# Second layer: the place of two exponentials in ScalarE's order

## What was changed

In ACT's part of an iteration the second exponential, `expo(1)`, is issued ahead of the square of Q (which the norm of Q needs) and no longer behind it. The fourth, `expo(3)`, is issued ahead of `normb(f + 2)`, the norm copy of x for the tile two ahead, and no longer behind it. The instructions themselves, their number and the waits that each carries are the same.

```diff
@@ act(), iteration(i) @@
                 e.activation(S[:, :], S[:, :], AF.Exp, scale=-1.0)._wait_ge(s_lg, p).then_inc(s_sig, 1)
+            if att:
+                expo(1)
             if full:
                 e.wait_ge(s_ss18, f)
                 e.activation(SQ[:, 0:D], P0[:, :], AF.Square)._wait_ge(s_q, f).then_inc(s_qsq, 1)
-            if att:
-                expo(1)
             if front:
...
                 rstd(f, lo, hi)
+            if att:
+                expo(3)
             if 1 <= f and f + 2 < NV:
                 normb(f + 2)
-            if att:
-                expo(3)
```

## What the kernel has to compute

```python
def b_layer(x, k, v):                     # shortened from the reference
    u = rms_norm(x, norm_g) @ w_in        # 1024 -> 2048: q and gate
    q = rms_norm(u[..., :1024], q_norm)   # per head of 64, 16 heads, 2 K/V heads
    gate = u[..., 1024:]
    s = q @ k_window - slope * dist       # own chunk of 64 and two before it
    p = softmax with a learned sink (s)
    o = p @ v_window
    return x + (o * silu(gate)) @ w_out
```

## Baseline

| what | value |
|---|---|
| median of 3 runs | 793.76 us (792.29 to 812.82) |
| the profiled execution's own time | 795.38 us |
| its span on the slowest core (core 3) | 794.3 us |
| spans of the cores | 782.4 to 794.3 us |
| granted TensorE clock of core 3, as a share of full speed | 0.909 |
| PE, DVE, ACT, POOL busy over the span | 77%, 78%, 68%, 57% |
| attention exponentials (L712) | 68, first at 498.3, last at 776.6 us, 1105 ns each |
| ACT idle ahead of them | 87.5 us, put down to the scores (PE PS L471) |
| first exponential of two tiles in a row | at 697.86 and 714.36 us |

### One profiled run, no edit

How to read it: one execution, slowest core, us unless ns; L and a number is a source line. 1 busy time by engine, 2 the same in 40 slices (tenths; PEclk the granted TensorE clock), 3 DMA queues, 4 the chain that set the end, 5 groups by cost and what they waited for, 6 DMA issues and landing times.

```text
span 794.3 us, 13762 instructions; the slowest of 8 cores (782.4 to 794.3 us)
## 1 busy us (share of the span) xinstructions
PE 611.0 (77%) x3781; PEld 324.4 (41%) x3781; DVE 618.6 (78%) x1191; ACT 543.2 (68%) x818; POOL 455.5 (57%) x446
## 2 busy tenths in 40 slices
PE   2574646676687799999987978888988888889574
PEld 0232223333343455455544433445554554545332
DVE  3476999999999999999987464567877678776843
ACT  3588968897887879696957462666665766656520
POOL 0234859787788767767665541454545545455461
PEclk9896776877789999999999799899999999999977
DMA  7974736566373527262514366765757666553321
GB/s 142 195 137 131 177 67 173 115 170 170 77 186 81 146 80 199 83 174 96 172 54 126 84 170 152 146 109 139 114 103 137 112 136 114 104 135 78 70 55 43
DMA packets 124483, 98.36 MB, mean 124 GB/s; under 512 B 102784, under 2 KB 104600, under 8 KB 124409
## 3 DMA queue, kind: packets, MB, share of 16 engines
q1 hardware_dynamic: 119225, 88.05, 45.9%
q0 software_dynamic: 5184, 9.44, 7.4%
HBM read 64.28 MB, written 18.19 MB: 104 GB/s over the span
## 4 chain that ended last, share of the span: by engine, by line
issue 26%; DVE 19%; PE 17%; ACT 17%; POOL 13%; DMA 6%; SPq 1%; DVEq 1%; ACTq 0%; POOLq 0%
PE PW L603 4%; DVE TI L1016 4%; POOL TI L1188 3%; POOL PTT L1146 3%; PE P L503 3%; POOL A L1178 3%; PE XP L572 2%; ACT PE L712 2%; DMA XS<-xt 2%; PE PG L586 2%; DVE SS L952 2%; DMA OGT<-OG 2%; DVE TI L1037 2%; ACT A L805 2%; DVE TMPO L931 2%
## 5 line engine op out<-in xcount | busy, mean ns | idle before, releaser
L1146 POOL TENSOR_TENSOR PTT<-PE,EAB 128x1024 bf16<-128x1024 f32 x68 | 145.4, 2139 | 136.9 <-ACT PE L712 134.5
L1016 DVE SCALAR_TENSOR_TENSOR TI<-XP,PVT,TI 128x384 f32<-128x384 f32 (+1 forms) x264 | 152.9, 597 | 25.9 <-ACT TI L775 24.0
L572 PE MATMUL XP<-XNT,WinX 128*128 128x387 bf16 (+1 forms) x704 | 154.9, 373 | 14.7 <-DMA XNT<-XNK 9.7
L712 ACT ACTIVATE PE<-PS,MNEG 128x1024 f32<-128x1024 f32 x68 | 75.1, 1105 | 87.5 <-PE PS L471 87.5
L1037 DVE TENSOR_TENSOR_SCAN TI<-LA,HC,TI 128x384 f32<-128x384 f32 (+1 forms) x88 | 103.1, 1172 | 11.9 <-POOL TI L1188 11.5
L572 PEld LDWEIGHTS XP<-XNT,WinX 128*128 128x128 bf16 x704 | 76.5, 110 | 78.8 <-issue 46.1
L1188 POOL TENSOR_TENSOR TI<-A,TI 128x384 f32<-128x384 f32 (+1 forms) x88 | 96.4, 1096 | 16.3 <-ACT A L805 16.0
L618 PE MATMUL GR<-XCb,WG 128*128 128x384 bf16 (+1 forms) x176 | 48.4, 361 | 69.4 <-POOL XCb L1163 35.6
L1178 POOL TENSOR_TENSOR A<-LA 128x384 f32<-128x384 f32 (+1 forms) x88 | 90.2, 1025 | 0.0
L1163 POOL CAST XCb<-TI 128x384 bf16<-128x384 f32 (+1 forms) x88 | 49.4, 562 | 64.7 <-DVE TI L1016 64.2
L1171 POOL TENSOR_TENSOR HG<-TI,SG 128x384 bf16<-128x384 f32 (+1 forms) x48 | 46.3, 966 | 63.6 <-DVE TI L1037 47.6
(11 more groups left out here) (155 smaller groups left out, 1156.5 us busy)
## 6 DMA issues: line engine op xcount, KB each, us to landing
XS<-xt SPq DMA_DIRECT2D x32, 512.0 KB, 4.7
x1d<-XR SPq DMA_DIRECT2D x18, 512.0 KB, 3.1
XR<-xt SPq DMA_DIRECT2D x17, 512.0 KB, 4.5
BST<-w_in_b SPq DMA_DIRECT2D x16, 512.0 KB, 5.8
XS<-x1d SPq DMA_DIRECT2D x9, 512.0 KB, 4.8
X<-x1d SPq DMA_DIRECT2D x9, 512.0 KB, 5.2
yp<-XS SPq DMA_DIRECT2D x8, 512.0 KB, 3.0
yp<-X SPq DMA_DIRECT2D x8, 512.0 KB, 2.9
```

The source lines that it names most:

```text
L572: ins = e.matmul(XP[s % NXP][:, 0:n + 3], WinX[:, c, kc, :], XNT[k % 2][:, kc, X0 - 3:X0 + n], start=(kc == 0), stop=(kc == NCH - 1))
L712: e.activation(PX[st % 2][:, :], PS[:, :], AF.Exp, bias=MNEG[:, 0:1])._wait_ge(s_sc, g + 1).then_inc(s_exp, 1)
L1016: e.scalar_tensor_tensor(TI[:, s % NTI, 0:n], XP[s % NXP][:, t:t + n], PVT[:, 8 * t + c:8 * t + c + 1], TI[:, s % NTI, 0:n], ALU.mult, ALU ...
L1146: e.tensor_tensor(PTT[st % 2][:, :].rearrange("p (b j q) -> p b j q", b=2, j=4), PX[st % 2][:, :].rearrange("p (b j q) -> p b j q", b=2, j=4),
```

## Timing with the edit

Faster: a run takes 1.3% less time than it did.

The kernel took 784.59 us (median of 4 runs) against 794.09 us for the kernel before in the same comparison: ratio 0.9868, 95% interval 0.9826 to 0.9911. The profiled execution has a span of 783.6 us on its slowest core (core 7), and the eight cores lie between 767.3 and 783.6 us. Medians beside a ratio are over all runs; the ratios, and the differences between medians given further down, leave out executions in which the cores of a die ran longer at a lower granted clock.

What follows compares the result with a forecast made beforehand. TensorE was taken as nearly the limit, waiting about 2 us of a 16.5 us tile. Of 0.90 + 0.59 = 1.5 us, about half arrives: 0.6 to 0.7 us in some 15 tiles, about 10 us, giving 784 us, range 776 to 793.

Steps and rivals of the forecast that it cites:

- The two terms: TensorE's two waits in a second-layer tile, for the second exponential and GpSimd's product: 0.90 + 0.59 = 1.5 us per tile.
- The first term: Second exponential starts 0.90 us earlier, ahead of Q's square; third scores and output projection move up by up to 0.9 us.
- The second term: Fourth exponential no longer stands behind the 1.06 us norm copy, removing the last values' 0.59 us wait for GpSimd's product.
- The release of VectorE: VectorE's gating product, held until GpSimd's product ends, comes free 0.9 us earlier, and with it the reduction for Q's norm.
- About half arrives: Of 1.5 us per tile about half was expected: 0.6 to 0.7 us in each of some 15 tiles, about 10 us.
- the other limit: The second half of the gate projection waits behind the held second gating product; transposed OG lands only just in time.
- The norm copy comes later, with two tiles of slack: On ScalarE the norm copy of x moves behind the fourth exponential; two tiles of slack were claimed, no cost given.
- The strongest way to the other side: VectorE's gating product held through two GpSimd products, 2.1 us more; net about 1.1 us per tile, 810 us; slower by over 2%: 0.06.

## Looking back

### Why the prediction was right, and where it was not

**The main cause.** The second exponential, issued ahead of Q's square, is what brought most of the gain. With that move alone the last 13 tile periods of the second layer took 208.2 us, with the whole change 208.8 us, before 216.9 us; in time it is 787.7 us, 1.03% below the kernel before, against 1.32% for the whole change. The third scores need the one score buffer that this exponential empties, and TensorE stood idle for it: 1.38 us a tile before, 0.47 us after, the same in all 88 tiles read in either kernel.

**The two terms, 0.90 and 0.59 us, sum 1.5 us a tile.** The sum was right as what could be had: with the load's wait taken out of the way (the square of x read a tile long loaded), the 13 periods came down to 197.3 us, that is (216.9 - 197.3) / 13 = 1.51 us a tile. The first term is seen line by line: 1.38 to 0.47 us is 0.91, and with this move alone the shortest tile fell from 16.50 to 15.59 us. The second term was credited to one move where either acts on it. It was said that the 0.59 us wait of the last values goes because the fourth exponential no longer stands behind the norm copy. With the fourth exponential alone moved that wait did go; but with the second alone moved it also fell, from 6.0 to 2.6 us (mean of the cores, over the 185 us from 530 to 715 us).

**The release of VectorE.** The prediction said that the gating product is held until GpSimd's product ends and so comes free 0.9 us earlier. The traces show it: 2.37 us before, 1.46 us after, in both cases to 0.27 to 0.29 us past the end of GpSimd's product, and 0.42 us where nothing runs on GpSimd. The Trainium skill ("SBUF — State Buffer", section "SBUF: two separate sides") calls the port pair that VectorE and GpSimd share an exclusive lock, held for a whole instruction, which an operation of VectorE with two SBUF inputs needs while GpSimd reads SBUF. This trace agrees: the gating product, which reads two SBUF tiles, is held until GpSimd's is done, while the residual sum, with one input in SBUF and one in PSUM, took 0.67 us during a GpSimd product and 0.68 us with none (kernel before).

**"About half arrives".** It did, 0.62 us a tile, and the rest was lost for the main reason that was given: the third exponential stays behind the square of x, which waits for a load. That it was half was in part luck: no line behind it said how late the load would land. After the change a tile took 14.7 to 14.9 us plus the square's wait for that load, in 83 of 88 tiles: 15.15 us where the wait was under 0.5 us, 16.53 us where it was over 1.5 us, while the kernel before took 16.59 and 16.79 us in these two classes. Two kernels show that this is a cause and not only a coincidence: with the third exponential also put ahead of that square it took 775.5 us, and with the square in its place but reading a tile long loaded 776.5 us, 9 and 8 us below the whole change. With a long wait the second gating product is held, as was said (2.25 us in a late tile), and the gate projection waits for the residual behind it, 2.9 us in 185 us where it was 0.4. For the transposed OG, named as the other limit, TensorE waited only 0.1 us in that stretch.

**What the prediction missed.** It let the third exponential keep its place behind the load and put nothing for a longer wait there; the wait grew. In the mean of the cores, in the same 185 us, the square waited 8.7 us for the load before, 10.4 us with the second exponential alone, 15.3 us with the fourth alone and 13.9 us with both. The load is issued inside the tile, behind the transposition of the last gating product, and took 4.5 to 4.8 us on average in every one of these kernels, while ScalarE stood ready for the square sooner after its issue: 3.89 us before, then 3.81, 3.57 and 3.62 us. So the fourth's move gave (216.9 - 213.5) / 13 = 0.27 us a tile alone, instead of 0.59 us; on top of the second exponential it shortened the tiles with a short wait by about 0.5 us, and gave nothing in the mean (208.8 and 207.7 us for 13 periods with it, 208.2 and 208.6 without). By medians the whole change is 2.1 and 4.0 us ahead of the second exponential alone in two comparisons, with overlapping intervals; whether the fourth's move is worth that stays open.

"The norm copy comes later, with two tiles of slack" looked at who reads the copy, and not at what is queued behind it: on SyncE the transposition of that copy and then the store of y wait for it, and the store moved about 1.1 us towards the next transposed OG and load of x. No harm from this shows in both pairs of traces: with the store 4.3 or 3.1 us ahead of that transposition, the load took 4.57 and 4.71 us in one pair of traces and 4.62 and 4.63 us in the other.

**The strongest way to the other side** was that VectorE's gating product is held through two GpSimd products in a row, 2.1 us more. The two in a row came about in most tiles (92 of 136), the double hold in none: every gating product that began within the first product of such a pair and was held ended 2.40 to 2.43 us after that product began, with 2.13 us for one product.

### What to carry to other kernels

The order on ScalarE counted here where a single buffer is emptied: put the instruction that frees it ahead of work that nobody waits for, and ask which other engine is released with it. After that, look at what the freed chain runs into next: here a load's wait that had cost next to nothing in the kernel before (up to about 1.7 us of it was hidden in a period of 16.5 us) set the period, and was worth about as much again as the change itself. The load, issued and used inside the tile, kept its own time whatever the code around it gained, 4.5 to 4.8 us on average in every kernel, so the shorter tile waited longer for it: look for such a transfer before adding up what a loop will gain.

### What the hardware showed that was not expected

When GpSimd has a second product ready and VectorE stands held by the first, VectorE goes between them: the pair then took 4.39 to 4.42 us, against 4.21 or 4.22 us in the five pairs whose first product overlapped a gating product by 0.1 us at most. The load of x, 512 KB, which SyncE issues among transpositions and the store of y, kept its reader waiting for 0.41 and 1.96 us in two tiles next to each other, while all 68 exponentials on the slowest core of the kernel before lay between 1093 and 1124 ns: what varied from tile to tile was the load. From issue to landing such loads took 3.5 to 6.5 us over all the traces, and what made single ones slow stays open.
